# A hybrid decoder layer on eight cores: a statistics sum, five query projections, output loads and two output tiles in other places

## The chip, the cores and the metric

The kernel runs on the eight cores of one Trainium2 chip. All cores run the same program on different halves of four sequences, and they never exchange data. Each core has a TensorE (PE), a VectorE (DVE), a ScalarE (ACT), a GpSimd (POOL) and a sync engine (SP) that only issues transfers and waits. The metric is the device time of the slowest core, in microseconds (us). Before the change the median of three runs is 1684.56 us (1684.06 to 1685.74).

## The reference, cut to what matters

```python
h = rms_norm(x, norm_g)
z = h @ w_in                      # val | glu | gate | q | k | v | attn gate
u = a_val * sigmoid(a_glu)
u = silu(layer_norm(causal_depthwise_conv(u)))
y_a = (u @ conv_pw_w + conv_pw_b) * silu(a_gate)
q = rms_norm(q per head); k = rms_norm(k per head)
o = dilated_attention_mixture(q, k, v)      # windows 128, 512, 2048
y_b = o * silu(b_gate)
out = x + concat(y_a, y_b) @ w_out
```

Model width is 2048, with 16 heads of 64 and a sequence of 4096. A core owns 2048 tokens of one sequence and computes keys and values for the 2048 tokens ahead of them as well.

## The kernel before, in words

All instructions are written out by hand, engine by engine, and each engine runs its own in order. Semaphores connect them; `e.wait_ge(*T.at(name, key))` holds the whole queue of an engine until the named event has happened.

**Keys and values** (lines 306 to 579). The tokens come in eight chunks k = 0 to 7 of 512. A chunk's x arrives in four pieces `xp` (for chunk 1 `xq`); ACT squares them (L346), POOL folds the squares (L360 to L365), one fp32 matmul with ones sums them over partitions (`pe_ss1`, L372), ACT turns the sum into a scale (`act_rs`, L378 and L380), and DVE writes the normed, transposed activations `hT` (L398). PE then runs eight key tiles (L415) and eight value tiles (L435) per chunk, each tile 16 matmuls of 512 columns. The chunks 0 and 1 come first with all their key tiles, then the value tiles of 0, then those of 1. `pe_ss1` of chunk 2 stands behind the last value tile of chunk 0. In `dve_v` the `hT` of the next chunk is written after the value copies m = 0 and m = 1 of a chunk; `sp_v` issues the x loads of the chunk after the next behind value store m = 1.

**Convolution and gates** (lines 582 to 880). This part ends with the gate projections (L634), the query tiles j = 0 to 4 (`pe_q`, L922, 16 matmuls each) and the pointwise projection: 32 tiles n of eight matmuls (L684), whose results DVE gates (L822). A query tile needs a norm: ACT squares it (L938), PE sums the squares with one matmul (`pe_qn`, L932), ACT takes Ln and Exp (L944, L946), DVE scales (L954, semaphore `qb`). Two PSUM banks, 6 and 7, hold the query tiles and their norms, so the next query tile has to wait for the Ln of this one (semaphore `qlg`).

**Attention** (lines 917 to 1142). Eight pairs of heads hp, each of 24 units, so `it` runs from 0 to 191. PE issues the scores of unit `it` (L992) and then the values of unit `it - 2` (L1027); between them ACT takes Exp (L1073) and DVE masks (L1115). Where `GAP[it]` is set, half a query tile (eight matmuls, L922) stands between the two. Query tile 31 is done in pair 6; pair 7 has no such fillers. Results of a pair go to `mxo`, from there to `mix_s` in DRAM; all but the last pair's are loaded back as `mix[:, c]` (L902, L905, L909), c = 0 to 14, on SP's queue, during pair 7. `wo[0]`, the first quarter of the output weights, is loaded by POOL (L274).

**Output** (lines 1144 to 1196). The output has 64 tiles n, each 16 matmuls over c. The first four compute c = 0 to 14 (L1159) while the last pair's result is being finished, then c = 15 (L1161). DVE adds the residual `xr` (L1174) from four buffers, SP loads `xr` (L1184) and stores `ot` (L1193). Tile n of PE waits for the addition of tile n - 8. The other three weight quarters `wo[1]` to `wo[3]`, 2 MB each, are issued by POOL one behind the other when the last pair is done (L282, L284).

Of the kernel before, what the change touches and what calls it, by code (L numbers as in the profile page):

```python
# [75 lines left out]
def build_once(table):  # L76
# [243 lines left out]
    def sp_v(e, k):  # L320
        for m in range(4):
# [5 lines left out]
            if m == 1 and 1 <= k < 6:  # L327
                sp_x(e, k + 2)
# [179 lines left out]
    def act_v(e, k):  # L508
# [8 lines left out]
        if k == 0:  # L517
            act_rs(e, 2)
# [120 lines left out]
    def pe_conv(e):  # L639
# [35 lines left out]
        for n in range(32):  # L675
            if n in (0, 2, 4):
                pe_q(e, 2 + n // 2, 0, 16)
# [8 lines left out]
            if n in (1, 3, 5):  # L686
                pe_qn(e, 2 + n // 2)
# [66 lines left out]
    def dve_conv(e):  # L754
# [115 lines left out]
    def sp_attn(e):  # L870
# [3 lines left out]
        for hp in range(8):  # L874
# [13 lines left out]
            for g in range(4):  # L888
                n = 4 * hp + g + 4
                if g == 1 and hp >= 1:  # L890
                    e.wait_ge(*T.at("mixb", (hp - 1, 3)))
                    if hp < 7:
# [7 lines left out]
            if hp == 6:  # L900
                for c in range(8):
                    e.dma_start(out=mix[:, c, :], in_=mix_s[c]).then_inc(*T.dma("mixl", c))  # L902
                for c in range(8, 13):
# [1 line left out]
                    e.dma_start(out=mix[:, c, :], in_=mix_s[c]).then_inc(*T.dma("mixl", c))  # L905
            if hp == 7:
                for c in (13, 14):
                    e.wait_ge(*T.at(f"mbst{c % 2}", c - 8))
                    e.dma_start(out=mix[:, c, :], in_=mix_s[c]).then_inc(*T.dma("mixl", c))  # L909
# [235 lines left out]
    def pe_out(e):  # L1145
        for n in range(64):
# [171 lines left out]
```

## Time and profile before

| what | value |
|---|---|
| median of three runs | 1684.56 us |
| profiled execution, its own time | 1681.79 us |
| span of its slowest core (core 2), first to last instruction | 1680.2 us |
| spans of all cores | 1671.1 to 1680.2 us |
| PE busy | 1554.6 us, 93% |
| DVE, ACT, POOL busy | 660.8, 645.3, 283.8 us |
| share of PE in the chain that ended last | 79% |
| DMA traffic | 209.97 MB, mean 125 GB/s |

The span is what the instructions cover; the execution's own time is 1.6 us longer. PE is busy nearly all the time, so time can only come from the places where it is not, or where its clock is not at the upper level. The rows further down show these places on core 2.

### The profile page before, as it was taken

The numbers are of one execution on the slowest core, as the hardware profiler recorded it, in microseconds if no ns is written. First come the engines' busy times: TensorE is split into PE (matmuls) and PEld (weight loads), VectorE is DVE, ScalarE is ACT, GpSimd is POOL, SyncE is SP. The second block draws the span as 40 slices with busy tenths as digits, with TensorE's granted clock in tenths as the row PEclk, the third lists the DMA queues.
The fourth block names the chain that finished last, engine by engine and source line by source line (L and its number), as shares of the span: only waits on it lengthen the run. The fifth ranks groups of instructions, "written<-read, shape, count | busy, mean of one in ns | idle before, by whom it ended". The sixth has DMA issues, their size and how long they took to land.

```text
span 1680.2 us, 25377 instructions; the slowest of 8 cores (1671.1 to 1680.2 us)
## 1 busy us (share of the span) xinstructions
PE 1554.6 (93%) x9292; PEld 771.8 (46%) x9292; DVE 660.8 (39%) x895; ACT 645.3 (38%) x959; POOL 283.8 (17%) x180
## 2 busy tenths in 40 slices
PE   3998999999999999999999999988888887889999
PEld 0443444444445555555444434444444444434444
DVE  2413224413312343432810003478888887321111
ACT  2541543453231122223565121288888887200000
POOL 1021430342102235222000000022121211100000
PEclk9999999999999999999999999999999997799999
DMA  9783245235332523433467620365565457895444
GB/s 245 135 207 101 91 142 151 67 109 151 77 80 42 107 60 73 89 79 76 112 152 151 136 38 38 117 151 119 132 142 141 121 133 177 200 250 168 153 154 131
DMA packets 166343, 209.97 MB, mean 125 GB/s; under 512 B 111824, under 2 KB 128720, under 8 KB 160208
## 3 DMA queue, kind: packets, MB, share of 16 engines
q1 hardware_dynamic: 158304, 168.50, 34.7%
q0 software_dynamic: 7920, 39.85, 14.9%
q8 instruction: 78, 1.28, 0.3%
q14 instruction: 41, 0.34, 0.1%
HBM read 189.91 MB, written 58.26 MB: 148 GB/s over the span
## 4 chain that ended last, share of the span: by engine, by line
PE 79%; DVE 6%; DMA 4%; issue 4%; ACT 4%; SPq 2%; POOL 0%; ACTq 0%; DVEq 0%; POOLq 0%
PE PP L600 13%; PE PP L634 13%; PE PP L415 13%; PE PP L435 13%; PE PP L1164 11%; PE PP L922 4%; PE PP L684 3%; PE PP L1027 2%; DVE pt L1115 2%; DMA xr<-xres 2%; PE PP L992 1%; PE PP L614 1%; DVE mxo L1141 1%; DMA xp<-xT 1%; ACT pt L1073 1%
## 5 line engine op out<-in xcount | busy, mean ns | idle before, releaser
L415 PE MATMUL PP<-hT,wk 128*128 128x512 bf16 x1024 | 235.1, 384 | 6.8 <-DVE hT L398 6.8
L600 PE MATMUL PP<-hT,ring 128*128 128x416 bf16 x1280 | 229.1, 339 | 0.0
L1073 ACT ACTIVATE pt<-PP 128x1024 bf16<-128x1024 f32 x192 | 190.4, 1019 | 97.8 <-PE PP L992 97.3
L435 PE MATMUL PP<-wv,hT 128*128 128x512 bf16 x1024 | 224.8, 381 | 0.0
L634 PE MATMUL PP<-hT,ring 128*128 128x512 bf16 x1024 | 221.5, 379 | 0.0
L1164 PE MATMUL PP<-wo,mix 128*128 128x512 bf16 x960 | 210.1, 382 | 6.8 <-DVE ot L1174 6.8
L600 PEld LDWEIGHTS PP<-hT,ring 128*128 128x128 bf16 x1280 | 125.1, 98 | 100.9
L1115 DVE TENSOR_TENSOR pt<-pt,masks 128x1024 bf16<-128x1024 bf16 x192 | 147.9, 796 | 42.9 <-ACT pt L1073 41.9
L415 PEld LDWEIGHTS PP<-hT,wk 128*128 128x128 bf16 x1024 | 100.6, 99 | 132.6 <-issue 14.4
L435 PEld LDWEIGHTS PP<-wv,hT 128*128 128x128 bf16 x1024 | 100.6, 98 | 124.4 <-issue 5.7
L634 PEld LDWEIGHTS PP<-hT,ring 128*128 128x128 bf16 x1024 | 100.2, 98 | 120.8
L1164 PEld LDWEIGHTS PP<-wo,mix 128*128 128x128 bf16 x960 | 94.5, 99 | 122.2 <-issue 10.5
L783 DVE SCALAR_TENSOR_TENSOR u<-th,PP 128x416 bf16<-128x416 f32 (+3 forms) x64 | 79.2, 1378 | 158.4 <-PE PP L600 158.4
L922 PE MATMUL PP<-hT,ring 128*128 128x512 bf16 x512 | 123.1, 386 | 11.0 <-ACT qln L944 11.0
L550 DVE SCALAR_TENSOR_TENSOR kTo<-PP,qkg,kln 128x512 bf16<-128x512 f32 x64 | 48.0, 751 | 210.2 <-ACT kln L484 204.2
L293 POOL TENSOR_TENSOR wcv<-tapc,half 128x6144 bf16<-128x6144 f32 x8 | 85.0, 10630 | 212.8 <-PE PP L614 127.6
L1174 DVE TENSOR_TENSOR ot<-PP,xr 128x512 f32<-128x512 f32 x64 | 44.2, 691 | 188.4 <-PE PP L1164 133.6
L1027 PE MATMUL PP<-pt,vcl 128*128 128x128 bf16 (+1 forms) x896 | 85.1, 238 | 24.1 <-DVE pt L1115 19.0
L954 DVE SCALAR_TENSOR_TENSOR qb<-PP,qkg,qln 128x512 bf16<-128x512 f32 x32 | 36.1, 1128 | 172.5 <-ACT qln L946 168.4
L1105 POOL TENSOR_TENSOR lnr<-lnr,sg 128x512 f32<-128x512 f32 x32 | 39.4, 1231 | 375.9 <-ACT lnr L1087 375.9
L360 POOL TENSOR_TENSOR sqp<-sqx 128x1024 f32<-128x1024 bf16 x24 | 51.0, 2126 | 244.4 <-ACT sqx L346 242.9
L491 ACT ACTIVATE ksq<-PP 128x512 bf16<-128x512 f32 x64 | 38.2, 597 | 123.6 <-PE PP L415 120.5
(89 smaller groups left out, 1439.6 us busy)
## 6 DMA issues: line engine op xcount, KB each, us to landing
xp<-xT SPq DMA_DIRECT2D x28, 1024.0 KB, 13.1
ring<-wsm POOLq DMA_DIRECT2D x40, 512.0 KB, 8.6
xr<-xres SPq DMA_DIRECT2D x64, 256.0 KB, 3.2
out<-ot SPq DMA_DIRECT2D x64, 256.0 KB, 2.2
v_s<-vst SPq DMA_DIRECT2D x32, 384.0 KB, 4.0
vcl<-v_s SPq DMA_DIRECT2D x32, 384.0 KB, 6.0
kT_s<-kTo SPq DMA_DIRECT2D x16, 512.0 KB, 3.1
kT<-kT_s SPq DMA_DIRECT2D x8, 1024.0 KB, 9.4
```

Source lines behind the costliest of these rows:

```text
L293: e.tensor_tensor(out=wcv[c % 2][:], in0=t3, in1=h3, op=ALU.mult).then_inc(*T.up("wcv", c))
L360: e.tensor_tensor(out=sqp[i][:], in0=sq[:, 0:1024], in1=sq[:, 1024:2048], op=ALU.add).then_inc(*T.up("sqp", (k, pc)))
L415: m = e.matmul(bank(KB[hp % 4]), lhsT=wk[hp][:, c, :], rhs=hT[:, c, (k % 4) * 512:(k % 4) * 512 + 512], start=(c == 0), stop=(c == 15))
L435: m = e.matmul(bank(6 + cb), lhsT=hT[:, c, t0:t0 + 128], rhs=wv[cb][:, c, :], start=(c == 0), stop=(c == 15))
L600: m = e.matmul(bank(b + n % 2)[:, 0:CH], lhsT=w[:, ck, :], rhs=hT[:, ck, CH * k:CH * k + CH], start=(ck == 0), stop=(ck == 15))
L634: m = e.matmul(bank(g), lhsT=w[:, ck, :], rhs=hT[:, ck, g * 512:g * 512 + 512], start=(ck == 0), stop=(ck == 15))
L783: m = e.scalar_tensor_tensor(out=dst, in0=i0, scalar=1.0, in1=i1, op0=ALU.add, op1=ALU.mult)
L922: m = e.matmul(bank(6 + j % 2), lhsT=w[:, ck, :], rhs=hT[:, ck, g * 512:g * 512 + 512], start=(ck == 0), stop=(ck == 15))
L1027: m = e.matmul(o, lhsT=v, rhs=p_, start=(first and k == 0), stop=True, skip_group_check=True)
L1073: e.activation(out=pt[n % 3][:], in_=PP[n % 2][:], func=AF.Exp, scale=0.125).then_inc(*T.up("exp", n))
L1115: e.tensor_tensor(out=pv, in0=pv, in1=m2, op=ALU.mult).then_inc(*T.up("mask", n))
L1164: m = e.matmul(bank(n % 8), lhsT=mix[:, c, 128 * tt:128 * tt + 128], rhs=wo[cb][:, c, :], start=(c == 0), stop=(c == 15))
```

## The change

Five edits. (1) The sum over chunk 2's squares, its scale, the `hT` copies and the x loads for chunk 3 move two value tiles later. (2) The query tiles 0 to 4 and their norm matmuls are spread between the pointwise tiles 0 to 8. (3) The `mix` loads count on four semaphores in place of one. (4) Output tiles 0 and 1 are computed for c = 0 to 14 inside pair 7, in four pieces at `it` = 178, 182, 186 and 190, in the banks 6 and 7; the tiles 2 to 5 take the part that 0 to 3 had, and all banks of the output part turn by six. (5) POOL issues `wo[1]` only when the first three `xr` have landed, `wo[2]` after output tile 8 and `wo[3]` after output tile 24.

```diff
@@ pool_program
         e.wait_ge(*T.at("mbst0", 6))
+        for i in range(3):
+            e.wait_ge(*T.at(f"xr{i}", i))
         e.dma_start(out=wo[1][:], in_=wo_d[1]).then_inc(*T.dma("wo1", 0))
         for i in (2, 3):
+            e.wait_ge(*T.at("oproj", 16 * i - 24))
             e.dma_start(out=wo[i][:], in_=wo_d[i]).then_inc(*T.dma(f"wo{i}", 0))
@@ sp_v
-            if m == 1 and 1 <= k < 6:
+            if m == (2 if k == 1 else 1) and 1 <= k < 6:
                 sp_x(e, k + 2)
@@ after_v (PE), act_v, dve_v
-                if k == 0 and n == 7:
+                if k == 1 and n == 1:
                     pe_ss1(e, 2)
...
-        if k == 0:
-            act_rs(e, 2)
+            if k == 1 and m == 0:
+                act_rs(e, 2)
...
-                if 1 <= k < 7 and m < 2:
-                    dve_hT(e, k + 1, 2 * m)
-                    dve_hT(e, k + 1, 2 * m + 1)
+                p = m - 1 if k == 1 else m
+                if 1 <= k < 7 and 0 <= p < 2:
+                    dve_hT(e, k + 1, 2 * p)
+                    dve_hT(e, k + 1, 2 * p + 1)
@@ pe_conv (act_conv is unchanged, dve_conv follows the new order)
-        for j in range(2):
-            pe_q(e, j, 0, 16)
-            pe_qn(e, j)
+        pe_q(e, 0, 0, 16)
...
-            if n in (0, 2, 4):
-                pe_q(e, 2 + n // 2, 0, 16)
+            if n in (2, 4, 6, 8):
+                pe_q(e, n // 2, 0, 16)
...
-            if n in (1, 3, 5):
-                pe_qn(e, 2 + n // 2)
+            if n in (0, 2, 4, 6, 8):
+                pe_qn(e, n // 2)
@@ sp_attn
-                    e.dma_start(out=mix[:, c, :], in_=mix_s[c]).then_inc(*T.dma("mixl", c))
+                    e.dma_start(out=mix[:, c, :], in_=mix_s[c]).then_inc(*T.dma(f"mixl{c // 4}", c))
@@ new, called from pe_attn
+    def pe_out2(e, k):
+
+        if k == 0:
+            e.wait_ge(*T.at("qb", 31))
+            e.wait_ge(*T.at("wo0", 0))
+        if k < 3:
+            e.wait_ge(*T.at(f"mixl{k}", (3, 7, 12)[k]))
+        else:
+            e.wait_ge(*T.at("mixl3", 14))
+        for t in range(2):
+            for c in range(4 * k, min(4 * k + 4, 15)):
+                e.matmul(bank(6 + t), lhsT=mix[:, c, 128 * t:128 * t + 128], rhs=wo[0][:, c, :], start=(c == 0), stop=False)
...
+            if it - 24 * 7 in (10, 14, 18, 22):
+                pe_out2(e, (it - 24 * 7 - 10) // 4)
             if it >= 2:
                 pe_values(e, it - 2)
@@ pe_out
-                    e.wait_ge(*T.at("mixl", 14))
-                    e.wait_ge(*T.at("wo0", 0))
-                    for k in range(4):
+                    for k in range(2, 6):
                         for c in range(15):
```

PE around the sum of chunk 2 (`sqp1`, `onesw`), in the value tiles of the chunks 0 and 1 (`wv0`, `wv1`); before:

```order
L435 MATMUL PP3<-wv0_72,hT_43 128x512 x16
L435 MATMUL PP3<-wv1_73,hT_43 128x512 x16
L372 MATMUL PP2<-sqp1_83,onesw_84 128x512
L435 MATMUL PP3<-wv0_72,hT_43 128x512 x16
L435 MATMUL PP3<-wv1_73,hT_43 128x512 x16
```

and now:

```order
L438 MATMUL PP3<-wv0_72,hT_43 128x512 x16
L438 MATMUL PP3<-wv1_73,hT_43 128x512 x16
L438 MATMUL PP3<-wv0_72,hT_43 128x512 x16
L438 MATMUL PP3<-wv1_73,hT_43 128x512 x16
L375 MATMUL PP2<-sqp1_83,onesw_84 128x512
```

The first two value tiles of chunk 1, 32 matmuls, now stand ahead of the sum.

PE where the gate projections end and queries (`hT,ring`), their norms (`qsq`) and the pointwise tiles (`scm,pww`, eight rows each) begin; before:

```order
L922 MATMUL PP<-hT,ring_85 128x512 x16
L932 MATMUL PP<-qsq_136,ones 128x512
L922 MATMUL PP<-hT,ring_85 128x512 x16
L932 MATMUL PP<-qsq_137,ones 128x512
L922 MATMUL PP<-hT,ring_85 128x512 x16
L684 MATMUL PP<-scm_110,pww 128x512
```

and now:

```order
L922 MATMUL PP<-hT,ring_85 128x512 x16
L686 MATMUL PP<-scm_110,pww 128x512
L686 MATMUL PP<-scm_112,pww 128x512
L686 MATMUL PP<-scm_114,pww 128x512
L686 MATMUL PP<-scm_116,pww 128x512
L686 MATMUL PP<-scm_118,pww 128x512
L686 MATMUL PP<-scm_120,pww 128x512
L686 MATMUL PP<-scm_122,pww 128x512
L686 MATMUL PP<-scm_124,pww 128x512
L932 MATMUL PP<-qsq_136,ones 128x512
L686 MATMUL PP<-scm_110,pww 128x512
L686 MATMUL PP<-scm_112,pww 128x512
```

A pointwise tile of eight matmuls now stands between a query tile and its norm, and another one between the norm and the next query tile.

PE in pair 7 at `it` = 178 (scores L992, values L1027, the new pieces L1062); before:

```order
L992 MATMUL PP<-qb_135,kT_126 128x128 x8
L1027 MATMUL PP<-pt_144,vcl_131 128x4x32
L1027 MATMUL PP<-pt_144,vcl_131 128x2x4x32
L1027 MATMUL PP<-pt_144,vcl_131 128x4x32 x2
L1027 MATMUL PP<-pt_144,vcl_131 128x2x4x32
L1027 MATMUL PP<-pt_144,vcl_131 128x4x32
L992 MATMUL PP<-qb_135,kT_126 128x128 x8
```

and now:

```order
L992 MATMUL PP<-qb_135,kT_126 128x128 x8
L1062 MATMUL PP<-wo_157,mix 128x512 x8
L1027 MATMUL PP<-pt_144,vcl_131 128x4x32
L1027 MATMUL PP<-pt_144,vcl_131 128x2x4x32
L1027 MATMUL PP<-pt_144,vcl_131 128x4x32 x2
L1027 MATMUL PP<-pt_144,vcl_131 128x2x4x32
L1027 MATMUL PP<-pt_144,vcl_131 128x4x32
```

Eight matmuls that read `wo[0]` and `mix` stand ahead of the values of unit 176, and so ahead of all that follows on PE. The other three pieces stand in the same way behind the scores of 182, 186 and 190.

## Rows read from the trace of the kernel before

**Rows 1.** the page: busy us (share) and the chain by engine

```profile
PE 1554.6 (93%) x9292; PEld 771.8 (46%) x9292; DVE 660.8 (39%) x895; ACT 645.3 (38%) x959; POOL 283.8 (17%) x180
PE 79%; DVE 6%; DMA 4%; issue 4%; ACT 4%; SPq 2%; POOL 0%; ACTq 0%; DVEq 0%; POOLq 0%
```

**Rows 2.** timeline at chunk 2's sum: start, us, instructions [idle before <-releaser]

```profile
136.92 2.05 PE L372 MATMUL PP<-sqp,onesw 128*128 128x512 f32 x2 [5.68 <-POOL sqp L365]
138.76 29.08 PE L435 MATMUL PP<-wv,hT 128*128 128x512 bf16 x128
...
154.81 5.38 DVE L398 SCALAR_TENSOR_TENSOR hT<-xp,gcol,rsb 128x512 bf16<-128x512 f32 x8
155.44 5.16 SPq L311 DMA_DIRECT2D xp<-xT  x4
...
171.94 1.90 ACT L346 ACTIVATE sqx<-xp 128x2048 bf16<-128x2048 f32 x1
```

**Rows 3.** the chain that ended last: a later sum (start, us)

```profile
196.98 0.86 PE PP L372 x2
```

**Rows 4.** DMA issues at 155.4 us: chunk 3's first x, us to landing

```profile
xp<-xT SPq DMA_DIRECT2D x1, 1024.0 KB, 8.8
```

**Rows 5.** timeline of PE where queries and pointwise tiles begin

```profile
1000.65 0.38 PE L932 MATMUL PP<-qsq,ones 128*128 128x512 bf16 x1 [0.95 <-ACT qsq L938]
1003.14 3.61 PE L922 MATMUL PP<-hT,ring 128*128 128x512 bf16 x16 [2.12 <-ACT qln L944]
1008.92 3.61 PE L922 MATMUL PP<-hT,ring 128*128 128x512 bf16 x16 [0.84 <-ACT qln L944]
1017.10 3.61 PE L922 MATMUL PP<-hT,ring 128*128 128x512 bf16 x16 [0.89 <-ACT qln L944]
```

**Rows 6.** timeline of PE: scores of 178 and 191, output

```profile
1413.99 0.62 PE L992 MATMUL PP<-qb,kT 64*128 64x128 bf16 x8
...
1434.91 0.62 PE L992 MATMUL PP<-qb,kT 64*128 64x128 bf16 x8
...
1443.97 15.42 PE L1159 MATMUL PP<-wo,mix 128*128 128x512 bf16 x60 [4.37 <-DMA mix<-mix_s]
```

**Rows 7.** DMA issues at 1402.6 us: us to landing

```profile
wo<-wo POOLq DMA_DIRECT2D x1, 2048.0 KB, 20.9
mix<-mix_s SPq DMA_DIRECT2D x1, 512.0 KB, 22.4
```

**Rows 8.** the chain on SP: fourth mix issue, last mix load

```profile
1401.44 1.58 SPq L902
...
1440.28 3.44 DMA mix<-mix_s
```

**Rows 9.** timeline of PE in pair 5, units as 178 to 191

```profile
1323.79 1.89 PE L922 MATMUL PP<-hT,ring 128*128 128x512 bf16 x8 [0.44 <-ACT qln L944]
1344.73 2.64 PE L922 MATMUL PP<-hT,ring 128*128 128x512 bf16 x8
1347.75 0.41 PE L992 MATMUL PP<-qb,kT 64*128 64x128 bf16 x8
```

**Rows 10.** timeline of the output's start: PE, POOL, DVE

```profile
1445.87 0.59 POOL L282 DMA_DIRECT2D wo<-wo  x1 [2.09 <-DVE mix L1141]
1460.09 27.79 PE L1164 MATMUL PP<-wo,mix 128*128 128x512 bf16 x128
1493.82 0.69 DVE L1174 TENSOR_TENSOR ot<-PP,xr 128x512 f32<-128x512 f32 x1 [12.28 <-DMA xr<-xres]
1494.65 35.53 PE L1164 MATMUL PP<-wo,mix 128*128 128x512 bf16 x152 [6.78 <-DVE ot L1174]
```

**Rows 11.** the page: DMA issues, us to landing as a median

```profile
xr<-xres SPq DMA_DIRECT2D x64, 256.0 KB, 3.2
```

**Rows 12.** DMA queues in the window 1467 to 1480 us: packets, MB, share

```profile
q0 software_dynamic: 140, 2.06, 92.5%
q1 hardware_dynamic: 139, 0.26, 8.4%
```

More of the change, by code:

```diff
@@ L814, in dve_conv @@
             e.tensor_tensor(out=y[:, c], in0=y[:, c], in1=rb, op=ALU.mult).then_inc(*T.up("yn", c))
-        dve_q(e, 0)
-        dve_q(e, 1)
         for n in range(32):
@@ L823, in dve_conv @@
                                    op1=ALU.mult).then_inc(*T.up("ya", n))
-            if n in (1, 3, 5):
-                dve_q(e, 2 + n // 2)
+            if n in (1, 3, 5, 7, 9):
+                dve_q(e, n // 2)
     def sp_gates(e):
@@ L896, in sp_attn @@
                                 ).then_inc(*T.dma(f"mbst{(hp - 1) % 2}", hp - 1))
+                if g == 1 and hp == 7:
+                    for c in (13, 14):
+                        e.wait_ge(*T.at(f"mbst{c % 2}", c - 8))
+                        e.dma_start(out=mix[:, c, :], in_=mix_s[c]).then_inc(*T.dma("mixl3", c))
                 if n < 32:
@@ L901, in sp_attn @@
                 for c in range(8):
-                    e.dma_start(out=mix[:, c, :], in_=mix_s[c]).then_inc(*T.dma("mixl", c))
+                    e.dma_start(out=mix[:, c, :], in_=mix_s[c]).then_inc(*T.dma(f"mixl{c // 4}", c))
                 for c in range(8, 13):
                     e.wait_ge(*T.at(f"mbst{c % 2}", c - 8))
[L905 to L909, printed above, removed]
+                    e.dma_start(out=mix[:, c, :], in_=mix_s[c]).then_inc(*T.dma("mixl2", c))
     def pe_q(e, j, c0, c1):
@@ L1151, in pe_out @@
                 e.wait_ge(*T.at("ot", n - 8))
-            if n < 4:
+            if n < 6:
                 if n == 0:
                     e.wait_ge(*T.at("exp", 191))
-                    e.wait_ge(*T.at("mixl", 14))
-                    e.wait_ge(*T.at("wo0", 0))
-                    for k in range(4):
+                    for k in range(2, 6):
                         for c in range(15):
-                            e.matmul(bank(k), lhsT=mix[:, c, 128 * k:128 * k + 128], rhs=wo[0][:, c, :], start=(c == 0), stop=False)
+                            e.matmul(bank((k + 6) % 8), lhsT=mix[:, c, 128 * k:128 * k + 128], rhs=wo[0][:, c, :],
+                                     start=(c == 0), stop=False)
                     e.wait_ge(*T.at("mixb", (7, 3)))
-                m = e.matmul(bank(n), lhsT=mix[:, 15, 128 * n:128 * n + 128], rhs=wo[0][:, 15, :], start=False, stop=True)
+                m = e.matmul(bank((n + 6) % 8), lhsT=mix[:, 15, 128 * n:128 * n + 128], rhs=wo[0][:, 15, :], start=False, stop=True)
             else:
                 for c in range(16):
-                    m = e.matmul(bank(n % 8), lhsT=mix[:, c, 128 * tt:128 * tt + 128], rhs=wo[cb][:, c, :],
+                    m = e.matmul(bank((n + 6) % 8), lhsT=mix[:, c, 128 * tt:128 * tt + 128], rhs=wo[cb][:, c, :],
                                  start=(c == 0), stop=(c == 15))
@@ L1173, in dve_out @@
                 e.wait_ge(*T.at(f"ost{n % 4}", n - 4))
-            e.tensor_tensor(out=ot[n % 4][:], in0=bank(n % 8), in1=xr[n % 4][:], op=ALU.add).then_inc(*T.up("ot", n))
+            e.tensor_tensor(out=ot[n % 4][:], in0=bank((n + 6) % 8), in1=xr[n % 4][:], op=ALU.add).then_inc(*T.up("ot", n))
     def sp_out(e):
```

## The prediction

> **What bounds the kernel now.** The page comes first: PE is busy for 93% of the span and holds 79% of the chain that ended last [rows 1]. No other engine is near it. An edit can therefore pay only where PE stands still or runs at the lower of its two clock levels (1.2 in place of 2.4 GHz). Next come the waits of PE in order of size, and the timelines around them. Four places answer to the five edits: the sum of chunk 2 [rows 2], the first queries [rows 5], the end of attention [rows 6] and the start of the output [rows 10]. The yardstick is a long run of 512-column matmuls: 128 of them last 27.79 us, so with 0.38 us for the last one each adds (27.79 - 0.38) / 127 = 0.2158 us [rows 10]. Each place is core 2's, the slowest, and I take the other seven to do the same.
>
> **Edit 1, the sum of chunk 2.** PE stands for 5.68 us ahead of the sum, because POOL has not folded the squares. It then runs slowly: the sum takes 2.05 us [rows 2] where a later one takes 0.86 [rows 3], and the 128 matmuls behind it last 29.08 us where the yardstick gives 27.79. Together 5.68 + 1.19 + 1.29 = 8.16 us. Two value tiles ahead of the sum are 32 x 0.2158 = 6.9 us of work, against 5.7 us of standing still, and POOL's input does not move, so the wait goes with 1.2 us to spare. What is late next? DVE now writes the `hT` of chunk 2 behind the second and third value copy. The value tiles then end at 138.76 + 29.08 - 8.16 = 159.7 us, and the third copy, whose tile ends two tiles (6.9 us) before that, is done near 153.5. The last two `hT` pieces take 5.38 us [rows 2] and end near 158.9, while the first key tile asks for its last quarter at 162. On SP the x loads of chunk 3 stand behind one more value store: I expect the first at 154.3 us, before it was 155.44, landing 8.8 us later [rows 4] at 163.1. ACT wants it at 171.94 - 8.2 = 163.7. That is close, and the price if it slips is that delay, under 1 us, on ACT alone. I count -8.2, between -6 and -8.3.
>
> **Edit 2, the queries.** Among the first query tiles PE waits 0.95, 2.12, 0.95 again, 0.84, 0.89 and 0.89 again: 6.64 us, of which each value stands once in the rows [rows 5]. Now eight pointwise matmuls, 8 x 0.2158 = 1.73 us, stand over ACT's square (needed 0.95 us) and eight more over Ln. From a norm's start to the next query tile the chain takes 0.38 + 0.84 = 1.22 us in the steady case, covered by norm and tile (1.94 us). The first has ACT's table load in it, 1003.14 - 1000.65 = 2.49 us, of which 0.55 stays. DVE's additions for `qb` have a slack of one query tile. So -6.1 us, at worst -5.
>
> **Edits 3 and 4, two output tiles inside pair 7.** The piece behind the scores of 178 needs `wo[0]` and the first four `mix` loads. The scores end near 1414.4 us [rows 6]. But `wo[0]` is issued at 1402.6 and lands 20.9 us later, at 1423.5; the fourth `mix` load starts issue at 1401.44 [rows 8] and lands after 22.4, at 1423.8 [rows 7]. Nothing in the change makes either earlier. PE takes its instructions in order, so the values of unit 176 and all behind them wait: 9.4 us of standing still that was not there. The other pieces need loads that land up to 1440.28 + 3.44 = 1443.7 us [rows 8]; a PE that is late by 9.4 us meets them landed.
>
> How fast the rest goes is read from pair 5, which has fillers of the same size at the same units: from the filler's start to the last scores 1347.75 - 1323.79 = 23.96 us [rows 9]. Two matmuls fewer give 23.5, and a slow restart costs about what it cost the 60 output matmuls, 15.42 - (59 x 0.2158 + 0.38) = 2.3 us [rows 6]. The last scores come at 1423.8 + 23.5 + 2.3 = 1449.6. The attention ended at 1443.97 - 4.37 = 1439.6, 4.7 us behind its last scores [rows 6], so it now ends at 1454.3. The remaining output starts 10.3 us later than before, with 30 matmuls fewer (6.5 us), and without the 4.37 us wait, which is already in the 1443.97. Half of the 2.3 us slow start should go too, as no stop stands ahead of it now: +10.3 - 6.5 - 1.1 = +2.7 us. Bounds: if 178 were not held, the last piece would still wait for 1443.7, and attention would end near 1443.7 + (1347.75 - 1344.73) [rows 9] - 0.5 + 4.7 = 1451, that is -0.6 net; with the slow clock throughout +5.4.
>
> **Edit 5, the output loads.** PE stands 6.78 us because the addition of tile 4 has no `xr`, and its next 152 matmuls take 35.53 us for 151 x 0.2158 + 0.38 = 32.97: 9.3 us in all. The cause is in the queues. While the `wo` quarters (POOL's queue, q0) are in flight, SP's queue q1 gets 139 packets to q0's 140, but 0.26 MB to 2.06 [rows 12]. A 256 KB transfer therefore takes as long as a 2 MB one. The next `xr` came 12.28 + 0.69 = 13.0 us behind the one before [rows 10], against 3.2 us when nothing competes [rows 11].
>
> In the new order, counted from the end of attention: before, POOL issued at 1445.87 - 1439.6 = +6.3. Now it waits for three `xr`, to about +10 to +12, and `wo[1]` lands near +28 to +31. Tile 8 is done at (9 x 16 - 30) x 0.2158 = +24.6, and `wo[2]` follows with hardly a break, to +42. The first store and `xr` 4, the second store and `xr` 5 share this stretch at one transfer per 13 us. PE needs addition 4 at 162 x 0.2158 = +35.0 and addition 5 at +38.4. Without a break `xr` 4 lands near +41 (a stop of 6 to 7 us and a slow restart, up to 9.9 together). With a break of 1 us it slips through and `xr` 5 is late by 3 us; with 2 us nothing is late. I take the middle, 5.5 us, so this edit gives -3.8, between -9.3 and +0.6. The third quarter, `wo[3]`, comes after tile 24, where PE is 24 us ahead of need; 13 us of it hide.
>
> The Trainium skill, DMA: Bandwidth & Descriptors, section Queues, rings and completion order, says that each DMA engine goes round robin between its queue rows, a packet at a time. The packet counts agree [rows 12]. By that rule spacing the quarters helps only where the space is real, so it speaks against a full gain of this edit; the case in which it bites is the second rival.
>
> **Sum.** -8.2 - 6.1 + 2.7 - 3.8 = -15.4 us. The profiled execution took 1681.79 us, and would take 1666.4. It lies 2.8 us under the median of 1684.56, to which the same step gives 1669.2. I predict 1669.
>
> **Rivals.**
> - The output wait goes fully: `wo[1]` lands before `wo[2]` has packets to move. Then -8.2 - 6.1 + 2.7 - 9.3 = -20.9, or 1663.7. For it speaks that tile 8 comes late if the output starts at the slow clock; against it that 24.6 and 28 lie in the wrong order. With a milder hold at 178 it reaches 1660.5.
> - The output wait stays whole (+0.6 in place of -3.8) and the hold costs its upper bound: -8.2 - 6.1 + 5.4 + 0.6 = -8.3, or 1676.3. For it speaks the packet count; against it that only one quarter at a time is in flight.
> - Slower: the piece at 190 is held by the last `mix` load, and with it the last units. This load is issued only after the last store has landed, on a queue that PE's hold does not move. Attention ends about 7.2 us behind this landing. To be slower by 0.2% (3.4 us) it must end 18.8 us later than 1454.3, so the load must land at 1466 and not at 1443.7. Against it: loads, stores and their order are the same as before up to that point.
> - The edits do nothing in sum, because the gains of the first two are given back where a later stage waits for transfers. Against it: PE holds 79% of the chain [rows 1], and no DMA wait is on it between these places.
>
> **Chances.** Forecast 45% (1666 to 1673); wait gone 27%; wait and hold in full 20%; slower 3%; nothing 2%; 3% for anything else, on both sides. The range that leaves out about 2 in 10 is 1661 to 1677. A difference under 0.2% (3.4 us) can't be told from none. Faster 95%, same 2%, slower 3%.
>
> **What would show it.** Right: no idle time ahead of the sum of chunk 2, which takes 0.86 us; one PE wait of about 0.5 us among the queries; PE waiting for DMA some 9 us behind the scores of 178; the output starting near 1440 us on the new clock (1454.3 less the 14.3 us of the first two edits); and a DVE addition waiting for `xr` near tile 12. Wrong: no wait at 178, which would say that the loads landed earlier; PE waiting for `hT` in chunk 2; an output without a wait for `xr`; or a second wait of PE at 186 or 190.

## The result and the profile after

The changed kernel takes 1663.22 us at the median, against 1684.31 us for the kernel before on the same chip: a ratio of 0.9876 with a 95% interval of 0.9859 to 0.9893, which makes it 20.9 us less (the two medians alone differ by 21.1). The forecast was 15.4 us less. In some executions the cores of one die show a lower granted clock and take some per cent longer: the ratios leave these out, the medians here and below hold them, which moves none by more than 0.9 us. The profiled execution took 1662.78 us. The page and the spans of three cores, first of the kernel after (busy us and share, the chain by engine; then span and granted clock):

```profile
PE 1534.9 (92%) x9146; PEld 769.7 (46%) x9292; DVE 659.6 (40%) x895; ACT 645.2 (39%) x959; POOL 283.9 (17%) x180
PE 79%; DVE 7%; issue 4%; ACT 4%; DMA 4%; SPq 2%; ACTq 0%; DVEq 0%
```

```profile
core 2: 1655.4 us, clock 0.985
...
core 4: 1661.2 us, clock 0.981
core 5: 1647.6 us, clock 0.988
```

The page says almost the same as before [rows 1]: PE at 92% in place of 93%, the chain again 79% PE. (The trace of this core, 4, holds 9146 of the 9292 matmuls, so a count of matmuls in its rows can be a few short; on the other seven cores PE is busy for 92 to 94% of the span.) It can't show where 20.9 us went. The spans can show something. They now reach from 1647.6 to 1661.2 us, and the time is that of the slowest. Core 2, which the prediction read, is 24.8 us shorter than before (1680.2), and it is no longer the slowest.

So the stretches are compared on all cores. This table is worked out from each core's timeline of PE; the values are means over the eight cores in us. "After" is the mean of two profiled executions of that kernel.

| Stretch of PE | before | after | change | forecast |
|---|---|---|---|---|
| start to the key tiles of chunk 2 | 166.2 | 157.0 | -9.2 | -8.2 |
| to the first query tile | 828.4 | 828.4 | 0 | 0 |
| to the start of attention | 82.4 | 75.3 | -7.1 | -6.1 |
| pairs 0 to 6 | 315.7 | 315.0 | -0.7 | 0 |
| pair 7 to the scores of 178 | 19.3 | 19.1 | -0.2 | 0 |
| scores of 178 to the output's start | 29.2 | 36.2 | +7.0 | +10.3 |
| output's start to PE's end | 232.3 | 219.8 | -12.5 | -11.4 |

By this table the mean core gained 22.6 us; the time, which is the slowest core's, fell by 20.9. (The last forecast is 6.5 + 1.1 + 3.8.)

**The sum of chunk 2.** Timeline of core 2 after, with start, us, instructions:

```profile
135.96 1.02 PE L375 MATMUL PP<-sqp,onesw 128*128 128x512 f32 x2
136.82 20.88 PE L438 MATMUL PP<-wv,hT 128*128 128x512 bf16 x94
...
151.58 5.38 DVE L401 SCALAR_TENSOR_TENSOR hT<-xp,gcol,rsb 128x512 bf16<-128x512 f32 x8
152.20 5.16 SPq L314 DMA_DIRECT2D xp<-xT  x4
157.54 2.75 PE L418 MATMUL PP<-hT,wk 128*128 128x512 bf16 x12
161.80 1.90 ACT L349 ACTIVATE sqx<-xp 128x2048 bf16<-128x2048 f32 x1
```

Against rows 2: no idle time stands ahead of the sum, it takes 1.02 us in place of 2.05, and the six value tiles behind it, 96 matmuls, run at full pace: 95 x 0.2158 + 0.38 = 20.88 us (two of them have no record). The last `hT` pieces end at 156.96, ahead of the first key tile, and ACT's first square of chunk 3 has no idle time put against it. So it is on all eight cores.

**The queries.** Core 4 after, PE:

```profile
988.58 1.89 PE L686 MATMUL PP<-scm,pww 128*128 128x512 bf16 x8
990.30 0.38 PE L932 MATMUL PP<-qsq,ones 128*128 128x512 bf16 x1
...
992.80 3.61 PE L922 MATMUL PP<-hT,ring 128*128 128x512 bf16 x16 [0.39 <-ACT qln L944]
```

Eight pointwise matmuls now stand over ACT's square and eight over Ln. Of the six waits [rows 5] one of 0.39 us is left.

**The end of attention.** Core 4 after, PE from the scores of 178 to the output:

```profile
1395.90 0.62 PE L992 MATMUL PP<-qb,kT 64*128 64x128 bf16 x8
...
1406.68 3.19 PE L1062 MATMUL PP<-wo,mix 128*128 128x512 bf16 x7 [10.16 <-DMA mix<-mix_s]
...
1434.52 13.11 PE L1172 MATMUL PP<-wo,mix 128*128 128x512 bf16 x58
1448.76 20.88 PE L1178 MATMUL PP<-wo,mix 128*128 128x512 bf16 x94
1476.45 181.47 PE L1178 MATMUL PP<-wo,mix 128*128 128x512 bf16 x816 [6.80 <-DVE ot L1188]
```

The first piece of an output tile waits 10.16 us for `mix`, where 9.4 was forecast, and so it is on every core, with 8.4 to 10.2 us. On three cores (0, 2 and 4) the third piece, behind the scores of 186, waits as well, 0.4 to 0.9 us: the prediction had named such a wait as a sign of being wrong. The output then starts at full pace, its first 60 matmuls (58 recorded) in 13.11 us where they took 15.42 [rows 6]. Its wait for an addition is still there on this core, 6.80 us. The 52 tiles behind it, 832 matmuls, last 181.47 us (816 recorded), where the full pace gives 831 x 0.2158 + 0.38 = 179.7: the restart cost 1.8 us.

**The output loads.** On the other cores this wait is another one. PE's waits for additions, core 0 to 7: 8.1, 0.5, 1.6 + 3.1, 3.7, 6.8, none, 0.3 + 4.3, none; before they were 4.3 to 8.4 on every core. Core 4 (POOL, then DVE) and core 5 (PE, POOL and DVE), both of the kernel after:

```profile
1446.78 0.59 POOL L284 DMA_DIRECT2D wo<-wo  x1 [7.92 <-DMA xr<-xres]
1459.83 0.53 POOL L287 DMA_DIRECT2D wo<-wo  x1 [12.46 <-PE PP L1178]
...
1475.61 0.69 DVE L1188 TENSOR_TENSOR ot<-PP,xr 128x512 f32<-128x512 f32 x1 [25.11 <-DMA xr<-xres]
```

```profile
1429.61 13.11 PE L1172 MATMUL PP<-wo,mix 128*128 128x512 bf16 x60
1440.81 0.59 POOL L284 DMA_DIRECT2D wo<-wo  x1 [6.85 <-DMA xr<-xres]
1443.86 56.49 PE L1178 MATMUL PP<-wo,mix 128*128 128x512 bf16 x261
1454.93 0.53 POOL L287 DMA_DIRECT2D wo<-wo  x1 [13.53 <-PE PP L1178]
1455.81 0.69 DVE L1188 TENSOR_TENSOR ot<-PP,xr 128x512 f32<-128x512 f32 x1 [10.21 <-DMA xr<-xres]
```

From issue to landing `wo[1]` takes 14.0 us on core 5 and 17.4 us on core 4, and `wo[2]` 20.0 us on both. Counted from the end of attention (1429.6 and 1434.5):

| Event | core 5 | core 4 |
|---|---|---|
| `wo[1]` issued | +11.2 | +12.3 |
| `wo[1]` landed | +25.2 | +29.7 |
| tile 8 done, `wo[2]` issued | +25.3 | +25.3 |
| PE's wait for the addition of tile 4 | none | 6.80 us |

On core 5 the quarters don't overlap, and the `xr` tiles slip between them. On core 4 they overlap by 4.4 us, and `xr` 4 comes at +41.1. The other cores fit. From core 0 to 7 the landing of `wo[1]` comes 4.6, 0.9, 3.3, 1.9 and 4.4 us behind the issue of `wo[2]`, then ahead of it on core 5, 2.6 us behind on core 6 and ahead on core 7; PE waits 8.1, 0.5, 4.7, 3.7, 6.8, 0, 4.6 and 0 us. The queues of core 4 between 1464 and 1476 us (packets, MB, share), where `wo[2]` is in flight:

```profile
q0 software_dynamic: 113, 1.85, 96.2%
q1 hardware_dynamic: 165, 0.31, 8.3%
```

and between 1466 and 1474 us:

```profile
q0 software_dynamic: 80, 1.31, 99.9%
q1 hardware_dynamic: 79, 0.14, 5.6%
```

It is the picture of rows 12: packets of like number, bytes six to one and more against the transfer that PE needs. The Trainium skill, DMA: Bandwidth & Descriptors, section Queues, rings and completion order, has each engine alternate between its queue rows a packet at a time. The 80 and 79 packets agree; the 113 and 165 of the longer stretch, in which q0 was not always at work, don't show it.

### The profile page after: what moved, and what is told of

The parts are those of the page before. It is cut to its first block, busy times and chain, and to the rows that moved or that the text cites. A ratio compares the mean times of both kernels' runs of the same rounds, so it can differ in the third digit from the quotient of the medians.

```text
span 1661.2 us, 25240 instructions; the slowest of 8 cores (1647.6 to 1661.2 us)
## 1 busy us (share of the span) xinstructions
PE 1534.9 (92%) x9146; PEld 769.7 (46%) x9292; DVE 659.6 (40%) x895; ACT 645.2 (39%) x959; POOL 283.9 (17%) x180
## 3 DMA queue, kind: packets, MB, share of 16 engines
q8 instruction: 78, 1.28, 0.3%
## 4 chain that ended last, share of the span: by engine, by line
PE 79%; DVE 7%; issue 4%; ACT 4%; DMA 4%; SPq 2%; ACTq 0%; DVEq 0%
PE PP L604 14%; PE PP L438 13%; PE PP L638 13%; PE PP L418 13%; PE PP L1178 11%; PE PP L922 4%; PE PP L686 3%; DVE pt L1130 3%; PE PP L1027 2%; DMA xr<-xres 2%; ACT pt L1088 1%; PE PP L992 1%; PE PP L618 1%; DVE mxo L1156 1%; DVE tot L1143 1%
## 5 line engine op out<-in xcount | busy, mean ns | idle before, releaser
L638 PE MATMUL PP<-hT,ring 128*128 128x512 bf16 x1003 | 220.4, 379 | 1.1
L1178 PE MATMUL PP<-wo,mix 128*128 128x512 bf16 x910 | 201.4, 381 | 7.8 <-DVE ot L1188 6.8
L1178 PEld LDWEIGHTS PP<-wo,mix 128*128 128x128 bf16 x928 | 91.1, 98 | 117.9 <-issue 9.9
L922 PE MATMUL PP<-hT,ring 128*128 128x512 bf16 x478 | 115.4, 382 | 11.4 <-ACT qln L944 6.6
L822 DVE SCALAR_TENSOR_TENSOR sga<-PP,pwb,sga 128x512 bf16<-128x512 f32 x32 | 24.0, 751 | 197.4 <-PE PP L686 196.4
L1027 PE MATMUL PP<-pt,vcl 128*128 128x128 bf16 (+1 forms) x896 | 82.8, 235 | 21.1 <-DVE pt L1130 18.7
## 6 DMA issues: line engine op xcount, KB each, us to landing
kT<-kT_s SPq DMA_DIRECT2D x8, 1024.0 KB, 10.1
```

What stands on the lines that cost most here:

```text
L638: m = e.matmul(bank(g), lhsT=w[:, ck, :], rhs=hT[:, ck, g * 512:g * 512 + 512], start=(ck == 0), stop=(ck == 15))
L922: m = e.matmul(bank(6 + j % 2), lhsT=w[:, ck, :], rhs=hT[:, ck, g * 512:g * 512 + 512], start=(ck == 0), stop=(ck == 15))
L1027: m = e.matmul(o, lhsT=v, rhs=p_, start=(first and k == 0), stop=True, skip_group_check=True)
L1178: m = e.matmul(bank((n + 6) % 8), lhsT=mix[:, c, 128 * tt:128 * tt + 128], rhs=wo[cb][:, c, :], start=(c == 0), stop=(c == 15))
```

## The experiments

Each of the ten kernels below is the kernel after with the edit shown, and each ratio is to the kernel before. The medians come from four sets of runs on more than one chip, and the kernel before differs between them by 1.3 us, so a difference of two medians is good to about 1 us. Terms as above: the "hold" is PE's wait of some 9 us behind the scores of 178, the "`xr` wait" PE's wait for an addition whose `xr` is late.

| Kernel | us | ratio (95%) | `xr` wait | hold |
|---|---|---|---|---|
| after | 1663.22 | 0.9876 (0.9859 to 0.9893) | 0 to 8.1, by core | yes |
| the same again | 1662.13 | 0.9875 (0.9857 to 0.9892) | 0 to 8.0, by core | yes |
| edit 1 undone | 1673.09 | 0.9932 (0.9913 to 0.9950) | 0 to 10.4, by core | yes |
| edit 2 undone | 1673.93 | 0.9941 (0.9924 to 0.9959) | 0 to 11.4, by core | yes |
| edits 3, 4 undone | 1654.84 | 0.9826 (0.9808 to 0.9844) | none | not there |
| edit 5 undone | 1676.32 | 0.9952 (0.9934 to 0.9970) | 13.1 to 17.6, all cores | yes |
| `wo` later | 1654.63 | 0.9835 (0.9818 to 0.9852) | none | yes |
| `wo` sooner | 1665.45 | 0.9899 (0.9880 to 0.9919) | 4.9 to 9.0, all cores | yes |
| early loads | 1652.73 | 0.9812 (0.9789 to 0.9835) | 0 to 7.5, by core | none |
| early loads, `wo` later | 1643.89 | 0.9768 (0.9744 to 0.9792) | none | none |
| the same without edits 3, 4 | 1650.10 | 0.9808 (0.9791 to 0.9825) | none | not there |

### Edit 1 undone (u1_sum_back)

```diff
-            if m == (2 if k == 1 else 1) and 1 <= k < 6:
+            if m == 1 and 1 <= k < 6:
                 sp_x(e, k + 2)
...
-                if k == 1 and n == 1:
+                if k == 0 and n == 7:
                     pe_ss1(e, 2)
...
```

> The changed kernel with edit 1 undone: sum, scale, hT copies and x loads of chunk 2 and 3 where they were. Theory (the wait and its slow restart are the whole effect of edit 1, and nothing downstream gives it back): 8.2 us slower than the changed kernel's 1663.2, so 1671.4, with PE waiting 5 to 6 us for POOL ahead of the sum on every core and chunk 2's key tiles starting at 164 to 168 us in place of 156 to 157.5. Rival (the 10 us by which core 2 gained up to there are partly the first x loads landing at other times, and edit 1 is worth more or less than its rows): under 5 or over 10 us.

Measured 1673.09 us. The key tiles of chunk 2 start at 165.7 us (mean of the cores), against 157.7 in the three kernels measured beside it that have edit 1 (edits 2, 4 or 5 undone): 8.0 us. On core 2 the wait stands where it was:

```profile
135.72 2.05 PE L375 MATMUL PP<-sqp,onesw 128*128 128x512 f32 x2 [5.68 <-POOL sqp L368]
```

The median lost 9.9 us, more than 8.0. In the profiled execution the rest lies at the other end of the kernel: its slowest core, 2, waits 9.34 us for an addition, and the worst wait of a core is 10.35 us.

### Edit 2 undone (u2_queries_back)

```diff
-        pe_q(e, 0, 0, 16)
+        for j in range(2):
+            pe_q(e, j, 0, 16)
+            pe_qn(e, j)
...
-            if n in (2, 4, 6, 8):
-                pe_q(e, n // 2, 0, 16)
+            if n in (0, 2, 4):
+                pe_q(e, 2 + n // 2, 0, 16)
...
```

> The changed kernel with edit 2 undone. Theory (six idle times of 6.6 us in sum come back, 0.4 us goes): the stretch from the first query tile to attention grows from 75.3 to about 82 us, and the kernel takes 6 to 7 us more than 1663.2, so 1669 to 1670. Rival (attention is bound at its start by transfers that the earlier start only waits for): under 3 us, with attention starting later against the last pointwise tile.

Measured 1673.93 us, 10.7 more than the kernel after and above what was expected. The stretch of the queries is 83.9 us long, against 75.3, on every core within 0.2 us. That is more than the 7.1 us by which it had become shorter, for a reason that PE's timeline of core 0 shows:

```profile
992.86 0.38 PE L936 MATMUL PP<-qsq,ones 128*128 128x512 bf16 x1 [0.95 <-ACT qsq L942]
995.35 5.23 PE L926 MATMUL PP<-hT,ring 128*128 128x512 bf16 x16 [2.12 <-ACT qln L948]
```

Behind the wait of 2.12 us the tile ran at the lower clock for a part of its length, 5.23 us in place of 3.61. In the kernel before it did not [rows 5]. The same wait can cost 1.6 us more or nothing. In the profiled execution the slowest core also waits 11.4 us for an addition, against 6.80 on that of the kernel after.

### Edits 3 and 4 undone (u4_tiles_back)

```diff
-            if it - 24 * 7 in (10, 14, 18, 22):
-                pe_out2(e, (it - 24 * 7 - 10) // 4)
...
-            if n < 6:
+            if n < 4:
...
```

> The changed kernel with edits 3 and 4 undone: no output piece in pair 7, output tiles 0 to 3 behind attention as before, the spaced output loads kept. Theory (the hold of 9 to 10 us at unit 178 eats what hiding 30 matmuls and the lost 4.4 us wait give): the output starts 4 to 5 us earlier than the 1429 to 1434 of the changed kernel less, but with 30 matmuls more; in sum within 3 us of 1663.2. Rival (the pieces pay for themselves, by holding the clock up as well): 5 us or more slower, 1668 and above.

Measured 1654.84 us, 8.4 us faster than the kernel after. Both expectations failed. Core 3, PE and POOL:

```profile
1427.60 14.65 PE L1173 MATMUL PP<-wo,mix 128*128 128x512 bf16 x60 [3.58 <-DMA mix<-mix_s]
1435.63 0.59 POOL L284 DMA_DIRECT2D wo<-wo  x1 [7.45 <-DMA xr<-xres]
1442.95 57.36 PE L1179 MATMUL PP<-wo,mix 128*128 128x512 bf16 x265
1460.93 0.53 POOL L287 DMA_DIRECT2D wo<-wo  x1 [24.70 <-PE PP L1179]
```

No core waits for an addition: 265 matmuls run through. Without output matmuls done ahead, tile 8 is done 33.3 us behind the start of the output and not 25.3, so `wo[2]` is issued 25.3 us behind `wo[1]` (1460.93 - 1435.63), and `wo[1]` took 14.0 and 17.4 us to land above. In the kernel after it is issued 13 to 16 us behind it. The tiles in pair 7 had taken the break away.

### Edit 5 undone (u5_loads_back)

```diff
-        for i in range(3):
-            e.wait_ge(*T.at(f"xr{i}", i))
         e.dma_start(out=wo[1][:], in_=wo_d[1]).then_inc(*T.dma("wo1", 0))
         for i in (2, 3):
-            e.wait_ge(*T.at("oproj", 16 * i - 24))
             e.dma_start(out=wo[i][:], in_=wo_d[i]).then_inc(*T.dma(f"wo{i}", 0))
```

> The changed kernel with edit 5 undone: the three later weight quarters issued one behind the other. Theory (two queues share the DMA engines packet by packet, so every core stands 6 to 8 us for its fifth xr, where in the changed kernel this was 0 on two cores and 3 to 8 on the others): cores 1, 3, 5 and 7 lose 5 to 9 us and the slowest core, which had the wait already, 1 to 3 us; 1664 to 1667. Rival (the spacing is worth its full 9.3 us on the slowest core too): 1672.

Measured 1676.32 us, 13.1 us slower than the kernel after and far above what was expected. Core 2, PE and one addition of DVE:

```profile
1434.27 13.11 PE L1169 MATMUL PP<-wo,mix 128*128 128x512 bf16 x58
...
1476.51 5.50 PE L1175 MATMUL PP<-wo,mix 128*128 128x512 bf16 x15 [10.09 <-DVE ot L1185]
1488.25 0.69 DVE L1185 TENSOR_TENSOR ot<-PP,xr 128x512 f32<-128x512 f32 x1 [11.89 <-DMA xr<-xres]
1489.09 6.24 PE L1175 MATMUL PP<-wo,mix 128*128 128x512 bf16 x17 [7.08 <-DVE ot L1185]
```

PE waits twice, 10.09 and 7.08 us, and runs slowly behind each. I had capped the loss at the 9.3 us of the kernel before. But this kernel reaches the tiles sooner: PE needs addition 3 at (11 x 16 - 30) x 0.2158 = +31.5 us and addition 4 at +35.0, while the `xr` tiles arrive, one in 13 us, at +41 and +54. With edit 4 in, edit 5 is worth 13.1 us.

### The same kernel again (after_again)

No edit.

> The changed kernel, unaltered, beside the three below on one chip. 1663 within 0.3%. Its profile shows again which cores wait for their fifth or sixth xr: if the wait is a matter of whether the third weight quarter's packets begin ahead of the second's end, the cores and the sizes (0 to 8 us) will differ from the first profile; if it belongs to a core, they will be the same.

Measured 1662.13 us. Cores 1, 2, 5 and 7 don't wait, cores 0, 4 and 6 wait 6.8 to 8.0 us, core 3 waits 3.3. Core 2 had waited 4.7 in the first execution and core 6 4.6. Cores 5 and 7 escaped in both, but with edit 2 undone, which changes nothing near the output, core 5 waited 11.4 us and core 7 5.6. It is a race, and no fixed property of a core.

But the cores don't draw singly. Take them in twos, 0 and 1, 2 and 3, 4 and 5, 6 and 7. In the nine kernels here in which `wo[1]` has the queue to itself for at least 13 us (all but those with edit 5 undone and with `wo` sooner), that is in 36 twos, one core's `wo[1]` always lands after 13.5 to 15.8 us and its neighbour's after 16.1 to 18.7. In the 20 twos of the five kernels with a race the longer wait is always the neighbour's with the slower load. In 35 of the 36 this is the core that reached the output later on its own timeline. The spans show it too: over eight executions of the kernel after, neighbours differ by 10.3 us in the mean, more than under any other way of putting the eight cores in twos. What a core shares with its neighbour, these runs don't show.

### Two quarters of `wo` eight tiles later (n1_wo_later)

If the overlap of the quarters makes the `xr` wait, a later trigger must remove it on every core, at the same hold.

```diff
-            e.wait_ge(*T.at("oproj", 16 * i - 24))
+            e.wait_ge(*T.at("oproj", 16 * i - 16))
```

> The changed kernel, with wo[2] and wo[3] issued after output tiles 16 and 32 and not 8 and 24. Nothing else. Theory (the wait for xr in the changed kernel comes from wo[2] following wo[1] without a break, packet for packet against xr): no wait for xr above 1 us on any core, all cores alike, the slowest loses its 7 to 8 us and 1 to 2.5 us of slow restart: 1653 to 1656. Rival (xr and output stores are slow by themselves with one quarter in flight): waits of 3 us and more stay, 1660 and above.

Measured 1654.63 us, within what was expected. Core 4, PE, POOL and DVE:

```profile
1431.98 14.65 PE L1172 MATMUL PP<-wo,mix 128*128 128x512 bf16 x60
1447.76 52.61 PE L1178 MATMUL PP<-wo,mix 128*128 128x512 bf16 x243
1462.31 0.69 DVE L1188 TENSOR_TENSOR ot<-PP,xr 128x512 f32<-128x512 f32 x1 [12.80 <-DMA xr<-xres]
1486.46 0.53 POOL L287 DMA_DIRECT2D wo<-wo  x1 [42.70 <-PE PP L1178]
```

The next addition that had to wait for its `xr` came at 1462.31, 30.3 us behind the output's start, in time. No core's PE waited. Between 1460 and 1475 us its queues show what the break gives (packets, MB, share):

```profile
q1 hardware_dynamic: 2938, 5.35, 101.2%
q0 software_dynamic: 5, 0.00, 0.0%
```

SP's queue moved 5.35 MB in 15 us, where beside a quarter it moved 0.31 in 12.

### And sooner (n6_wo_sooner)

```diff
-            e.wait_ge(*T.at("oproj", 16 * i - 24))
+            e.wait_ge(*T.at("oproj", (5, 24)[i - 2]))
```

> The changed kernel, with wo[2] issued after output tile 5 and not 8 (wo[3] after tile 24 as before). Theory (an xr is late where the third quarter's packets begin before the second's end; the 24.6 us at which wo[2] went out lay on this edge, so the cores differed): with wo[2] about 10 us sooner there is no break on any core. Every core then waits for xr, about 7 to 10 us in one or two pieces, the spread between cores shrinks, the mean of the cores rises by some 5 to 7 us and the slowest by 1 to 3: 1664 to 1667. Rival (cores differ for another reason, such as which of two shares a memory): the same cores-with and cores-without, and a mean that does not move.

Measured 1665.45 us. Now every core waits, 4.9 to 9.0 us. Core 1, PE and POOL:

```profile
1428.75 13.11 PE L1172 MATMUL PP<-wo,mix 128*128 128x512 bf16 x60
1440.74 0.59 POOL L284 DMA_DIRECT2D wo<-wo  x1 [7.65 <-DMA xr<-xres]
1443.71 0.53 POOL L287 DMA_DIRECT2D wo<-wo  x1 [2.37 <-PE PP L1175]
1472.88 27.44 PE L1178 MATMUL PP<-wo,mix 128*128 128x512 bf16 x113 [9.00 <-DVE ot L1188]
```

The median is only 2.2 us above the kernel after, while the mean core lost 4.4 us (a span of 1658.5 against 1654.1), a little less than the 5 to 7 expected. That fits: the slowest core had waited already. The cores still differ, by 8.9 us, and on three of the four twos `wo[1]` again takes some 3 us longer on one neighbour.

### `wo[0]` and eight `mix` loads one pair earlier (n2_early)

The hold is a wait for loads. `wo[0]` is moved from pair 7 to pair 6, and `mix` loads 0 to 7 ahead of pair 6's last stores.

```diff
-            if hp == 7:
-                e.wait_ge(*T.at("qproj", 31))
-                e.dma_start(out=wo[0][:], in_=wo_d[0]).then_inc(*T.dma("wo0", 0))
             for g in range(4):
                 gate_inverse(e, hp, g)
+                if hp == 6 and g == 0:
+                    e.wait_ge(*T.at("qproj", 31))
+                    e.dma_start(out=wo[0][:], in_=wo_d[0]).then_inc(*T.dma("wo0", 0))
...
+                if g == 1 and hp == 6:
+                    e.wait_ge(*T.at("qproj", 31))
+                    for c in range(8):
+                        e.dma_start(out=mix[:, c, :], in_=mix_s[c]).then_inc(*T.dma(f"mixl{c // 4}", c))
             if hp == 6:
-                for c in range(8):
-                    e.dma_start(out=mix[:, c, :], in_=mix_s[c]).then_inc(*T.dma(f"mixl{c // 4}", c))
```

> The changed kernel, with wo[0] issued by GpSimd behind the first gate_inverse of pair 6, and the first eight mix loads by the sync engine behind the second vcl load of pair 6, both as soon as query tile 31 is done, some 12 to 15 us earlier. Theory (the 9 to 10 us hold at unit 178 is the landing of wo[0] and of the fourth mix load and nothing else): the hold is gone or under 2 us, the output starts 7 to 10 us earlier, 1654 to 1657. Rival (the loads now collide with vcl and key loads of pair 7, which become the hold, or the last mix load at 1443.7 on the old clock becomes the bound at unit 190): 1661 and above, with PE waiting for vcl or for mix at unit 190.

Measured 1652.73 us, slightly better than expected. Core 6, SP's queue and PE:

```profile
1368.52 14.73 SPq L907 DMA_DIRECT2D mix<-mix_s  x6
...
1398.67 2.07 PE L1064 MATMUL PP<-wo,mix 128*128 128x512 bf16 x7 [0.33 <-DVE acc L1143]
...
1468.77 31.49 PE L1180 MATMUL PP<-wo,mix 128*128 128x512 bf16 x129 [7.23 <-DVE ot L1190]
```

The loads are issued from 1368.5 us on, where the fourth went out at 1401.4 in the kernel before [rows 8], and the piece behind 178 waits 0.33 us for DVE and no longer for a transfer. The stretch from the scores of 178 to the output is 25.5 us (mean), against 36.2. The `xr` wait stays on six cores, 2.6 to 7.5 us.

### Both (n3_both), and both without the tiles in pair 7 (n4_early_no_tiles)

The edits of the last two headings together; then these without edits 3 and 4.

> The two edits above together. Theory (two separate waits on one path): their gains add, 1645 to 1649. Rival (an earlier output start puts wo[1] and the first xr into other traffic and brings the wait back): no better than the better one of the two.

> Both new edits (early loads of wo[0] and of eight mix tiles, later wo[2] and wo[3]), and edit 4 undone, so no output piece in pair 7. Theory (with the hold gone, the pieces hide their 30 matmuls at last, 6.5 us less what pair 7 grows by): slower than the kernel with both edits and the pieces (1643.9) by 3 to 6 us, so 1647 to 1650. Rival (pair 7 grows by as much as the pieces take, since PE is on its critical path): the same 1644 within 2 us.

Measured 1643.89 and 1650.10 us, the one 1.1 us under and the other 0.1 us over the range expected. The first is the fastest kernel of the study, at 0.9768 (0.9744 to 0.9792) of the kernel before. Its page, and PE on core 7, the slowest:

```profile
PE 1541.6 (94%) x9292; PEld 767.9 (47%) x9292; DVE 660.7 (40%) x895; ACT 645.6 (39%) x959; POOL 284.0 (17%) x180
```

```profile
1397.79 3.45 PE L1064 MATMUL PP<-wo,mix 128*128 128x512 bf16 x8
...
1423.46 13.11 PE L1174 MATMUL PP<-wo,mix 128*128 128x512 bf16 x60
1437.70 62.54 PE L1180 MATMUL PP<-wo,mix 128*128 128x512 bf16 x289
```

On this core no piece waits, and 289 matmuls run to the end of the window without a stop; on cores 1 and 5 the third piece waits 1.28 and 1.12 us for `mix`, and no core waits for an addition. The spans lie between 1636.7 and 1641.5 us: with the race gone, the cores agree within 4.8 us and not 13.6. The two tiles are worth 1650.10 - 1643.89 = 6.2 us here, near the 30 x 0.2158 = 6.5 us of their matmuls. Attention did not grow by them: from the scores of 178 to the output it takes 25.7 us with the pieces and 26.3 without (means of the cores), so they fill time in which PE stood.

## Why it came out as it did

**Edit 1: right.** Forecast 8.2 us, measured 8.0 between kernels with and without it. The mean start became 9.2 us shorter; what exceeds 8.0 is not the edit's, for with the edit undone the start still is 0.5 us shorter than before, and two executions of the kernel after differ by 0.9. None of the latenesses that the prediction priced (`hT`, the x loads) came. The sum itself takes 1.02 us where 0.86 was expected.

**Edit 2: right in mechanism, 1.0 us short in size.** Forecast 6.1, measured 7.1. A part was mis-sized: each stop costs more than the idle time beside it. PE's last matmul before a stop is shown with 0.38 us, while in a run it adds 0.2158; so a stop costs 0.16 us beyond its bracket. For five to six stops removed that is 0.8 to 1.0 us.

**Edits 3 and 4: the hold right, the pace behind it wrong.** The hold was forecast at 9.4 us and measured at 8.4 to 10.2 on every core (7.4 to 10.6 in the repeat). Then the prediction took 23.5 + 2.3 + 4.7 = 30.5 us from the resumed piece to the end of attention, read from pair 5 [rows 9]. Measured were 1434.52 - 1406.68 = 27.8 us on core 4, 26.4 on core 2 and 25.7 in the kernel without a hold. That term failed, by 2.7 us on core 4 and 4.1 on core 2, and with it the sign that the output would start near 1440 us: it started at 1431.2 on core 2. What differs is that beside pair 5's units ACT and DVE also work on the next pair's query norms (PE waits for `qln` there [rows 9]), and pair 7 has no next pair. That this makes the difference is argued and was not tried by itself. In sum the forecast was +2.7 us. The measured sum is nothing: the kernel with `wo` later has the tiles and no `xr` wait (1654.63), the one with edits 3 and 4 undone has neither tiles nor `xr` wait (1654.84). PE's gain of 30 matmuls is paid for by the hold. A smaller slip is in the slow start of the output: the prediction let half of its 2.3 us go, and all of it went (15.42 to 13.11 us).

**Edit 5: the case in between, and two ends of it on one chip.** The prediction saw three outcomes: wait gone, `xr` 5 late, wait whole at 6 to 7 us with `xr` 4 near +41. The cores took them all: none on cores 5 and 7, 0.5 us on core 1, 3.7 to 4.7 on three, and 6.80 on core 4 with `xr` 4 at +41.1. The worst wait, 8.1 us on core 0, is in none of the three: there `xr` 4 landed in time, at +31.4, and `xr` 5 only at +45.7. Which one a core gets hangs on how far the landing of `wo[1]` reaches past the end of tile 8. Over the 40 cores of the five kernels with a race, an overlap of up to 0.9 us came with a wait of 0 to 0.8 us, 1.5 to 3.3 with 2.6 to 6.8, and 3.7 to 5.5 with 5.6 to 11.4. Taking the middle was right for the mean core. It was the wrong reading of the metric: a time set by the slowest of eight cores takes the bad end if that comes on two or three cores in eight, and here one of every two neighbours had the slower load. The term for the slowest core should have been a gain near 0 and not 3.8.

**The sum.** The forecast reached -15.4 us with errors of both signs. On the mean core it missed 7.2 us, in rounded parts 1.0 at the start, 1.0 at the queries, 0.9 from there to the scores of 178, which no term covers, 3.3 behind them and 1.1 in the output. The slowest core gave a part of it back. It lay 3.5 us above the mean core before (1680.2 against 1676.7) and lies 7.1 above it now (1661.2 against 1654.1). It also is another core. Core 4, relative to itself before, gained 7.7 us at the start and 7.1 at the queries, lost 0.5 from there to the scores of 178 and 10.0 behind them, and gained 5.6 in the output: it is 9.9 us shorter. It had been the fastest core before, with its key tiles at 164.4 us, against 167.7 on core 2. Core 2 is 24.8 us shorter: -10.1 at the start, -7.1 at the queries, -2.6 from there to the scores of 178, +7.0 behind them, -12.2 in the output. That the cores change places was no step of the prediction.

So the forecast came as near as it did because two errors partly cancelled: it had the gain of the mean core a third too small, and it took no account of what the slowest core loses against the mean. The first rival, a gain of 20.9 us or 1663.7, has the measured number, and that is luck: it stands on the output wait going fully, and on the slowest core 6.80 us of it were left.

**The single undos don't add up.** They cost 9.9, 10.7, -8.4 and 13.1 us, 25.3 in sum where the change gave 20.9. All four work on the same `xr` race at the end: undoing edit 4 removes the wait, undoing edit 5 doubles it, and undoing 1 or 2 came with a worse draw of it on the slowest core (9.3 and 11.4 us). Whether edits 1 and 2 have a part in this draw or it is chance, is open; the worst wait of a core was 8.1 and 8.0 us in two executions of the kernel after, but on core 6 it was 4.6 in the one and 8.0 in the other.

**What the change lost, and its repair.** Against the repeat of the kernel after, measured beside them, the race is worth 7.5 to 8.8 us (1662.1 to 1654.6, and 1652.7 to 1643.9) and the early loads 9.4 to 10.7 (1662.1 to 1652.7, and 1654.6 to 1643.9). Both effects are there with and without the other, so they are two separate causes.

## What to carry to other kernels

Work moved ahead needs its inputs moved ahead with it: the two output tiles gave nothing until their loads were issued a pair sooner, and then 6.2 us. A bulk load should start from an event that can't come before the last bulk load has landed, since a small load that PE needs comes late beside a big one; here a quarter of the weights whose load began between 1.5 us after and 5.5 us before the landing of the one ahead of it made a race, and in every two neighbours one core waited longer than the other. Where the slowest core sets the time, read every core's wait and forecast the worst, not the middle.

## What was unexpected of the hardware

A 256 KB load on SP's queue takes 3.2 us in the median [rows 11], and beside a 2 MB load of POOL's queue two of them landed 13 us apart in the kernel before [rows 10], and 9 to 15 us apart on cores of the kernel after that waited. In 12 us the two queues moved 1.85 MB against 0.31; without the other, SP's moved 5.35 MB in 15 us.

Of two neighbouring cores one gets its 2 MB load in 13.5 to 15.8 us and the other in 16.1 to 18.7, in 36 cases of 36.

Restarts of PE cost from nothing to 2.9 us: 2.12 us of standing still left the next 16 matmuls at 3.61 us in one kernel [rows 5] and at 5.23 in another, 6.80 us cost 1.8 more, and 9.00 us with `wo` sooner cost 2.9 (113 matmuls in 27.44 us, where 112 x 0.2158 + 0.38 = 24.55). Between the stops the granted clock stays near its upper level, 2.4 GHz: 0.981 to 0.988 as a mean, on eight cores whose PE is busy for 92 to 94% of the span. The Trainium skill, TensorE: Matmul & The Clock Gate, section Seeing it yourself, says that once three cores of a die run dense matmuls the die is held at 13/16 of the clock. The profiled executions don't agree: 128 matmuls of 512 columns took 27.79 us [rows 10], and by that rule, an estimate, would have taken about 34. The four cores of one die did show a granted clock of 0.813 to 0.819 in one execution with early loads, near 13/16 = 0.8125. What brings it on, no run here shows. Measured pace was the right base for every term here.
